# A two-layer hybrid streaming encoder: x loaded by feature tile behind the first weights, the bias table's copy moved, and finer waits in the mixer

## The edit

It has six parts. The transfers: the first weights go out first, then x in eight transfers with a semaphore each, the constants after the second. The bias table: its product goes to PSUM banks 6 and 7, its copy by ACT stands behind the first norm's root, and its store by POOL behind the first feed-forward half. The value product `v0`/`v1` does all matmuls with the high weights before it waits for the low ones, and the wait for both value tiles to be read out moves from ahead of the indexer's scores to ahead of branch B. The scores of branch C wait until VectorE has read the scores before (`s_read`), where they waited for the negated maximum (`bias_ready`). The first two tiles of `w_o` are computed together by `first_pair`, one merged feature tile after the other, where all eight were waited for. POOL's split of a branch's output goes by feature tile, its four copies first.

```diff
         @blk.sync
-            sp.dma_start(xT[:], d["x"]).then_inc(S["x_in"], 16)
-            sp.dma_start(cst[:], d["cst"]).then_inc(S["consts_in"], 16)
             sp.dma_start(gain[:], d["gains"]).then_inc(S["gain_in"], 16)
...
-            for f in range(NSLOT):
+            load(one("w_up", 0, 0), 2048, 0)
+            for k in range(2):
+                sp.dma_start(xT[:, k, :], d["x"][:, k, :]).then_inc(x_in[k], 16)
+            sp.dma_start(cst[:], d["cst"]).then_inc(S["consts_in"], 16)
+            for k in range(2, KD):
+                sp.dma_start(xT[:, k, :], d["x"][:, k, :]).then_inc(x_in[k], 16)
+            for f in range(1, NSLOT):
                 load(one("w_up", 0, f), 2048, f)
...
         @blk.gpsimd
-            pool.wait_ge(S["tab_sb"], 1)
-            pool.dma_start(d["t5"], topw_tab[0:H, :].unsqueeze(1).broadcast_to([H, P, NREL])).then_inc(S["table_out"], 16)
...
                 ffn(l, PC_A, CH_A)
+                if l == 0:
+                    pool.wait_ge(S["tab_sb"], 1)
+                    pool.dma_start(d["t5"], topw_tab[0:H, :].unsqueeze(1).broadcast_to([H, P, NREL])).then_inc(S["table_out"], 16)
...
                 def split(b, o, n):
-                    alone(pool)
-                    nc.gpsimd.tensor_copy(o_h[b][:], o).then_inc(S["split"], 1)
-                    pool.wait_ge(S["split"], l * 4 + n + 1)
-                    nc.gpsimd.tensor_tensor(o_l[b][:], o, o_h[b][:].bitcast(F32), ALU.subtract).then_inc(S["split"], 1)
+                    for k in range(4):
+                        alone(pool)
+                        nc.gpsimd.tensor_copy(o_h[b][:, k, :], o[:, k, :]).then_inc(S["split"], 1)
+                    for k in range(4):
+                        pool.wait_ge(S["split"], l * 16 + n + k + 1)
+                        nc.gpsimd.tensor_tensor(o_l[b][:, k, :], o[:, k, :], o_h[b][:, k, :].bitcast(F32), ALU.subtract).then_inc(S["split"], 1)
...
         @blk.tensor
-                last = mm(PS[0:H, c, 0:320], relb[0:32, :], onehot[0:32, 320 * c:320 * c + 320], start=True, stop=True)
+                last = mm(PS[0:H, 6 + c, 0:320], relb[0:32, :], onehot[0:32, 320 * c:320 * c + 320], start=True, stop=True)
             last.then_inc(S["tab_ps"], 1)
-            pe.wait_ge(S["tab_sb"], 1)
...
                     if k == KD + LAG - 2 and spread_at_end:
+                        pe.wait_ge(S["tab_sb"], 1)
                         spread(l, spread_at_end)
...
+                    pe.wait_ge(S["w_high"], l * PC_LAYER + PC_M + piece + 1)
+                    for s in range(5):
+                        for kk in range(2):
+                            k, n = 2 * i + kk, slice(512 * kk, 512 * kk + 512)
+                            for m, x in enumerate((uT_r, u_lm)):
+                                mm(PS[:, banks[s], :], tokens(x, k, s), w_h[:, n], start=k == 0 and m == 0, stop=False)
                     pe.wait_ge(S["w_low"], l * PC_LAYER + PC_M + piece + 1)
                     for s in range(5):
                         for kk in range(2):
                             k, n = 2 * i + kk, slice(512 * kk, 512 * kk + 512)
-                            for m, (x, w) in enumerate(((uT_r, w_h), (u_lm, w_h), (uT_r, w_l))):
-                                ins = mm(PS[:, banks[s], :], tokens(x, k, s), w[:, n], start=k == 0 and m == 0, stop=k == KD - 1 and m == 2)
+                            ins = mm(PS[:, banks[s], :], tokens(uT_r, k, s), w_l[:, n], start=False, stop=k == KD - 1)
...
                 pe.wait_ge(S["cache_in"], (l * N_CACHE + N_CACHE) * 16)
-                for name in ("v0", "v1"):
-                    pe.wait_ge(vacated[TILE[name] % 2], l * T_LAYER + turn_of(name) + 3)
...
-                for name in ("kB2", "kB3"):
+                for name in ("v0", "v1", "kB2", "kB3"):
                     pe.wait_ge(vacated[TILE[name] % 2], l * T_LAYER + turn_of(name) + 3)
                 branch_b(l)
...
                 pe.wait_ge(S["gate_out"], l * N_MERGE + N_MERGE + 1)
-                pe.wait_ge(S["merge_ready"], l * KD + KD)
-                for n in range(KD):
-                    split_tile(f"wo{n}", [merged_h[:, k, :] for k in range(KD)], [merged_l[:, k, :] for k in range(KD)], *OUT_PIECES[n][:2])
+                pe.wait_ge(S["br_out"], l * N_MERGE + N_MERGE + 1)
+                m_h, m_l = [merged_h[:, k, :] for k in range(KD)], [merged_l[:, k, :] for k in range(KD)]
+                for n in range(2):
+                    open_tile(l, TILE[f"wo{n}"] % 2, turn_of(f"wo{n}"))
+                first_pair(l, l * PC_LAYER + PC_M + PIECE_OF["wo0"],
+                           [ring_r[:, (ch + OUT_PIECES[n][0]) % NSLOT, OUT_PIECES[n][1]:OUT_PIECES[n][1] + 1024] for n in range(2)],
+                           m_h, m_l, ("merge_ready", l * KD), piece_m)
+                for n in range(2, KD):
+                    split_tile(f"wo{n}", m_h, m_l, *OUT_PIECES[n][:2])
...
-                        pe.wait_ge(S["bias_ready"], step_of(l, c, q))
+                        pe.wait_ge(S["s_read"], l * N_STEP + q)
...
         @blk.scalar
-            act.wait_ge(S["tab_ps"], 1)
-            A(topw_tab[0:H, :].rearrange("p (a b) -> p a b", a=2), PS[0:H, 0:2, 0:320], ACT.Copy).then_inc(S["tab_sb"], 1)
...
                 root(l, pre)
+                if l == 0 and v == 0:
+                    act.wait_ge(S["tab_ps"], 1)
+                    A(topw_tab[0:H, :].rearrange("p (a b) -> p a b", a=2), PS[0:H, 6:8, 0:320], ACT.Copy).then_inc(S["tab_sb"], 1)
...
         @blk.vector
-            dve.wait_ge(S["x_in"], 16)
-            dve.sem_inc(S["xnew"], 8)
             dve.wait_ge(S["gain_in"], 16)
             dve.wait_ge(S["consts_in"], 16)
...
-                        link(l, V.scalar_tensor_tensor(out=x, in0=PS[:, 0:2, 0:w], scalar=SCALE_C, in1=t5, op0=ALU.mult, op1=ALU.add))
+                        V.scalar_tensor_tensor(out=x, in0=PS[:, 0:2, 0:w], scalar=SCALE_C, in1=t5, op0=ALU.mult,
+                                               op1=ALU.add).then_inc(S["s_read"], 1)
+                        dve.wait_ge(S["s_read"], l * N_STEP + q + 1)
+                        alone(dve)
...
             for k in range(KD):
+                dve.wait_ge(x_in[k], 16)
+                alone(dve)
+                dve.sem_inc(S["xnew"], 1)
                 split_input(0, "pre_a", 0, k)
```

More of the change, by code:

```diff
@@ L256, in build @@
         S = {n: sem(n) for n in (
-            "consts_in", "x_in", "gain_in", "table_out", "table_in", "xnew", "hready", "sq_ready", "sq_used",
+            "consts_in", "gain_in", "table_out", "table_in", "xnew", "hready", "sq_ready", "sq_used",
             "root", "inv", "spread_first", "spread", "rstd_in", "yscaled", "cache_in", "rows_out", "y_out", "idx_done", "idx_rel", "idx_acc",
             "sel_ready", "lat_ready", "rope_step", "qr_ready", "dve_step", "act_step", "sb_done", "sb_soft",
-            "sb_sp_ready", "sb_cum", "sb_later", "sb_a_ready", "sb_pv", "sb_out", "s_done", "bias_ready", "probs_ready",
+            "sb_sp_ready", "sb_cum", "sb_later", "sb_a_ready", "sb_pv", "sb_out", "s_done", "s_read", "bias_ready", "probs_ready",
             "pt_done", "pt_copied", "pv_done", "rinv_ready", "norm_ready", "branch_out", "t5_in01", "t5_in2", "t5_in3", "t5s_in",
@@ L265, in build @@
         vacated = [sem("tile_vacated0"), sem("tile_vacated1")]
+        x_in = [sem(f"x_in{k}") for k in range(KD)]
         loaded = [sem(f"slot_loaded{i}") for i in range(NSLOT)]
@@ L527, in _ @@
                 pool.wait_ge(S["branch_out"], l * N_PAIR + 5 + 2)
-                split(0, qAn, 2)
+                split(0, qAn, 8)
                 for m in range(KD, 2 * KD):
@@ L654, in split_product, with first_pair @@
                 ins.then_inc(done[u] if last else S["half_read"], 1)
-            def first_pair(l, piece, w_l, x_h, x_l, h0, buf, before=None, spread_at_end=None):
+            def first_pair(l, piece, w_l, x_h, x_l, ready, buf, before=None, spread_at_end=None):
                 for k in range(KD + LAG):
@@ L662, in first_pair @@
                             before(k)
-                        pe.wait_ge(S["hready"], l * 24 + h0 + k + 1)
+                        pe.wait_ge(S[ready[0]], ready[1] + k + 1)
                         for g in range(2):
@@ L694, in ffn @@
                     open_tile(l, g, t0)
-                first_pair(l, l * PC_LAYER + p0, [ring_r[:, c0 % NSLOT, g * 1024:g * 1024 + 1024] for g in range(2)], u_h, u_lo, h0,
+                first_pair(l, l * PC_LAYER + p0, [ring_r[:, c0 % NSLOT, g * 1024:g * 1024 + 1024] for g in range(2)], u_h, u_lo, ("hready", l * 24 + h0),
                            piece_h, lambda k: square_sum(l, pre, k), pre)
@@ L739, in mixer @@
                     open_tile(l, g, T_M)
-                first_pair(l, l * PC_LAYER + PC_M, [ring_r[:, ch % NSLOT, g * 1024:g * 1024 + 1024] for g in range(2)], u_h, u_lo, 8,
```

(6 more changed lines are left out.)

## The computation

```python
def ffn_half(x, pre_g, w_up, w_down, post_g):
    h = rmsnorm(x, pre_g)
    gate, up = jnp.split(h @ w_up, 2, axis=-1)
    y = (jax.nn.silu(gate) * up) @ w_down
    return x + 0.5 * rmsnorm(y, post_g)

def mixer(x, l, past, P, rel_bias):
    ...
    u = rmsnorm(x, P['mix_pre_gain'][l])
    # u @ w_in is split into the parts of three branches and three gates
    ...
    # o_a: latent attention; o_b: stick-breaking attention;
    # o_c: an indexer's score selects keys, then attention over them with a bias by distance
    merged = (jax.nn.sigmoid(g_a) * (o_a.reshape(b, t, MIX_W) @ w_br[0])
              + jax.nn.sigmoid(g_b) * (o_b.reshape(b, t, MIX_W) @ w_br[1])
              + jax.nn.sigmoid(g_c) * (o_c.reshape(b, t, MIX_W) @ w_br[2]))
    y = merged @ P['w_o'][l]
    return x + rmsnorm(y, P['mix_post_gain'][l]), new_rows

# each layer: ffn_half, mixer, ffn_half
```

## Baseline

| | |
|---|---|
| median of 3 runs | 3166.37 us (3164.2 to 3168.84) |
| the profiled execution | 3163.76 us, its span 3161.2 us |
| mean granted TensorE clock | 0.979 of full |
| TensorE matmul (PE) busy | 2998.1 us, 95% |
| weight load (PEld) busy | 2757.1 us, 87% |
| VectorE (DVE) / ACT / POOL busy | 47% / 32% / 33% |
| bytes moved, mean rate | 252.44 MB, 80 GB/s |

### Its profile

The page is one execution under the profiler, slowest core; times in us unless marked ns, Lnnn a source line. Parts: engine busy times, 40 slices in busy tenths (PEclk is TensorE's granted clock), DMA queues, the critical chain, the costliest instruction groups (busy, mean ns, idle before and its releaser), DMA issues. The chain is left out here.

```text
span 3161.2 us, 53726 instructions
## 1 busy us (share of the span) xinstructions
PE 2998.1 (95%) x22966; PEld 2757.1 (87%) x22966; DVE 1484.6 (47%) x1645; ACT 1004.7 (32%) x1625; POOL 1052.9 (33%) x493
## 2 busy tenths in 40 slices
PE   8999979999999989999999999799999999899997
PEld 7999977956878989999999999769577889899997
DVE  4555132854355445553265541337543553555522
ACT  3222233363445232222232222332634442322221
POOL 3334423312232424334333343333031324334332
PEclk9999989999999999999999999899999999999998
DMA  6222232112111222222212222321021113122221
GB/s 184 80 93 69 86 110 100 58 46 68 45 57 64 83 93 94 80 85 74 108 67 80 93 74 74 112 103 63 29 78 41 64 61 113 66 93 82 78 83 65
DMA packets 43100, 252.44 MB, mean 80 GB/s; under 512 B 6049, under 2 KB 6145, under 8 KB 26817
## 3 DMA queue, kind: packets, MB, share of 16 engines
q1 hardware_dynamic: 37008, 232.63, 20.7%
q0 software_dynamic: 5840, 17.50, 2.1%
q10 hardware_dynamic: 96, 0.08, 0.0%
HBM read 234.33 MB, written 15.85 MB: 79 GB/s over the span
## 5 line engine op out<-in xcount | busy, mean ns | idle before, releaser
L428 POOL TENSOR_TENSOR ring_r<-ring,piece_h 128x1024 fp32r<-128x1024 f32 (+1 forms) x240 | 630.3, 2628 | 1015.1 <-ACT piece_h L1150 1015.1
L1150 ACT ACTIVATE piece_h<-ring 128x1024 fp32r<-128x1024 f32 (+1 forms) x240 | 275.0, 1147 | 1147.4 <-PE PS L652 1144.1
L428 POOL TENSOR_TENSOR ring_r<-ring,piece_m 128x1024 fp32r<-128x1024 f32 (+1 forms) x166 | 352.1, 2127 | 843.3 <-ACT piece_m L1150 843.1
L647 PE MATMUL PS<-uT_r,piece_h 128*128 128x272 f32 x2688 | 556.8, 289 | 3.9 <-ACT piece_h L1150 3.9
L647 PE MATMUL PS<-u_l,piece_h 128*128 128x272 f32 x2688 | 557.0, 288 | 0.0
L652 PE MATMUL PS<-uT_r,ring_r 128*128 128x272 f32 x3232 | 438.1, 288 | 0.0
L647 PEld LDWEIGHTS PS<-uT_r,piece_h 128*128 128x128 f32 x2688 | 421.8, 188 | 4.8 <-ACT piece_h L1150 4.8
L647 PEld LDWEIGHTS PS<-u_l,piece_h 128*128 128x128 f32 x2688 | 421.9, 188 | 0.0
L652 PEld LDWEIGHTS PS<-uT_r,ring_r 128*128 128x128 f32 x3232 | 417.5, 188 | 0.0
L647 PE MATMUL PS<-act_l,piece_h 128*128 128x272 f32 x1408 | 292.4, 290 | 0.0
L647 PE MATMUL PS<-act_h,piece_h 128*128 128x272 f32 x1408 | 291.7, 288 | 0.0
(11 more groups left out here) (245 smaller groups left out, 4473.9 us busy)
## 6 DMA issues: line engine op xcount, KB each, us to landing
ring<-in_w_up SPq DMA_DIRECT2D x88, 1024.0 KB, 4.8
ring<-in_w_dn SPq DMA_DIRECT2D x64, 704.0 KB, 4.1
ring<-in_w_mg SPq DMA_DIRECT2D x48, 768.0 KB, 4.3
ring<-in_w_in SPq DMA_DIRECT2D x22, 1024.0 KB, 4.8
ring<-in_w_out SPq DMA_DIRECT2D x8, 1024.0 KB, 5.2
x_spill<-xT SPq DMA_DIRECT2D x2, 2176.0 KB, 8.9
xT<-x_spill SPq DMA_DIRECT2D x2, 2176.0 KB, 9.0
ring<-in_w_vb SPq DMA_DIRECT2D x8, 512.0 KB, 3.3
```

Source lines behind the costliest of these rows:

```text
L428: nc.gpsimd.tensor_tensor(ring_r[:, ch[0] % NSLOT, at:at + n], w, hi, ALU.subtract).then_inc(S["w_low"], 1)
L647: mm(PS[:, 2 * u + b, 0:HALF], w, x[k][:, HALF * b:HALF * b + HALF], start=first and k == 0 and n == 0, stop=False)
L1150: A(buf[:, hs, 0:n], ring[:, ch % NSLOT, at:at + n], ACT.Copy).then_inc(S["w_high"], 1)
```

## Expected

The prediction took TensorE, busy for 95% of the span, as the bound. Gains of 7 (start), 10 (w_o), 11 (branch C), 3 (value tiles) and 0 us sum to 31, counted as 29: 3137 us, range 3128 to 3150.

## On the chip

Change in run time: -1.1%.

The changed kernel took 3132.14 us as the median of four runs (3130.65 to 3136.14), beside 3167.57 us for the kernel before on the same chip. The ratio is 0.9891, with a 95% interval from 0.988 to 0.9903: 31 to 38 us less. It was forecast at 3137 us.

A forecast was written before the change was run, and what follows sets the result against it.

The forecast's parts named there:

- value tiles' wait: Ahead of the indexer's scores: 6.1 us of waiting; first scores overlap the read-out, second pair still needs ScalarE; gain 3 us.
- start: Kernel start: with weights, two x tiles and constants sent first, first matmul near 10 us instead of 17.4; gain 7 us.
- w_o's first pair: Start of w_o in each layer: seven merged tiles are ready, so the new order fills TensorE's idle gap; gain 10 us.
- branch C's score wait: Branch C: scores waited 15.7 us for the negated maximum; they may now start after the PSUM read; gain 11 us.
- GpSimd's finer split: GpSimd's split of a branch's output in smaller pieces: off the path, gain 0 us.
- TensorE bounds the kernel: Whole kernel: TensorE is busy for 95% of the span, no matmul goes away, so the gain is idle time removed.
- The new order fills that gap: Start of w_o: seven merged tiles are ready by then, so the idle gap is filled, 4.3 us a layer.
- about 1 us more because the weight loads behind the gap ran slow: Start of w_o: a further gain of about 1 us a layer on top of 4.3 us, from slow weight loads.
- VectorE's heavy steps may keep a little: Branch C: VectorE may keep a little of the 15.7 us wait, so the gain was put at 11 us.
- The discount of 2 us: Whole kernel: of the 31 us summed, 29 are counted, since waits for ScalarE may grow a little.

## Review

### Why the prediction was right in its time and not in its terms

TensorE is busy for 95% of the span before the change, and the change takes idle time out of its queue. The time fell from 3167.57 to 3132.14 us, by 31 to 38 us. The forecast was 3137 us, and that it came so close is in part luck, as errors in both directions cancelled. The main cause, worth two fifths of it, is branch C, the indexed attention: its scores no longer wait until VectorE has formed the negated maximum, and GpSimd's split of a branch's output no longer blocks VectorE. With these two parts alone the kernel took 3151.5 us beside 3166.32 us, a ratio of 0.9957 where the whole change has 0.9891, and branch C shrank from 101.2 us on average to 94.4 us in each layer, over all traces that have both parts: 13.7 us of about 34. The value tiles' wait, the start and `w_o` brought the rest:

| part | forecast | from the stages of all traces, two layers |
|---|---|---|
| start | 7 | 5.7 (17.5 to 11.7) |
| w_o's first pair | 10 | 5.4 (66.5 to 63.8, twice) |
| branch C's score wait | 11 | 9.8 (101.2 to 96.3, twice) |
| GpSimd's finer split | 0 | 3.9 (96.3 to 94.4, twice) |
| value tiles' wait | 3 | 9.2 (281.8 to 277.2, twice) |
| sum | 31, counted as 29 | 34.0 |

Each stage time holds idle time and, in an amount that changes from trace to trace, matmuls at the lower clock. The ratios of the parts run alone add up as well: 0.0043 for branch C with the split, 0.0027 for the start, 0.0027 for the value tiles' wait and 0.0012 for `w_o` make 0.0109, and the whole change measured 0.0109; each of these is uncertain by about 0.001.

- **TensorE bounds the kernel, and its idle time is what the change is worth: right for three quarters.** The waits named in the forecast went away, and the time followed: of the 31.5 us between the two traces 23.9 us were idle time of TensorE. The other 7.6 us were matmuls that ran faster, the same 22966 of them at a mean granted clock of 0.982 instead of 0.979. Apart from 1 us a layer at `w_o`, the forecast had no term for that.
- **The start, 7 us: right mechanism, size off by 1.3 us.** The first matmul was put near 10 us and came at 11.5. The weights were with ScalarE at 6.1 us, but x's first high part came only at 9.3 us, and it needed VectorE's remainder after that, which took 1.40 us beside GpSimd's split of the weights where later ones took 0.77. The table load of 1.28 us that ScalarE now does behind the weights' arrival looks like the culprit and isn't: with that load done early x's first high part still came at 9.2 us, and the first matmul at 12.8 us, as VectorE's remainder then took 2.81 us beside GpSimd.
- **w_o, 10 us: mis-sized, it brought 5.4 us.** "The new order fills that gap" held, 5.3 us of idle time became 1.0 in each layer. What failed is that nothing was set against it, though the new order makes a wait of its own, and with it the further "about 1 us more because the weight loads behind the gap ran slow". Computed together, the two tiles ended together. ScalarE could split the third tile's weights and read out the first tile only after that, with no matmuls left to hide it, and TensorE stood idle for 1.93 us and then, in three of the four layers traced with this order, ran slow again. With tile 0 finished ahead of tile 1 this wait fell to 0.17 us and the stage from 64.2 and 62.6 us to 60.9 us.
- **Branch C's score wait, 11 us: 9.8 us, near by luck.** With this wait alone changed, the 15.7 us fell to 1.3, but 8.8 us turned up as waits of the gate and branch products for ScalarE and VectorE. "VectorE's heavy steps may keep a little" had the direction, but more than half was kept: TensorE's idle time in branch C fell by 2.9 us a layer, 5.8 us in all. The other 4 us are clock, which the forecast didn't count: 3.4 us of the stage ran at the lower clock in each layer, against 7.2 us on average with the old wait.
- **The finer split, 0 us because "off the path": wrong.** It brought 1.4 us a layer at the same clock, 2.8 us in all; the rest of the table's 3.9 us is clock. In one piece GpSimd's subtraction ran for 4.88 us, and VectorE's instruction on 128x2 elements beside it took 4.08 us instead of 0.17. The page SBUF — State Buffer of the Trainium skill, section Who interferes with whom, says that GpSimd and VectorE share a pair of ports, that whichever instruction comes first can hold it to its end, and that a `tensor_scalar` may need it; the trace agrees, as GpSimd's had begun 0.8 us earlier and both ended within 0.02 us of each other. In four pieces the same small instruction took 0.48 us.
- **The value tiles' wait, 3 us: the idle time nearly right, the clock left out; it brought about 9 us.** TensorE stood idle for 3.0 us a layer ahead of the indexer's scores, until both value tiles were read out. The forecast counted half of that as gain, since the second pair of scores would still wait for ScalarE. That wait is there and costs 1.0 us, so 2.0 us a layer are gained, 4.0 in all: in layers where the clock was never lowered, the stage from the value product to branch A took 278.3 us with the old wait and 276.3 without. The rest is clock. Over the ten layers with the old wait this stage ran at the lower clock for 7.8 us on average, over the six without for 2.3 us. Part of that may be chance, as one layer without the wait had 13.7 us of it, and one with the wait had none. Doing the high weights first brought nothing measurable: from the value product to the indexer's scores it was 28.6 us with and without it.
- **The discount of 2 us, from 31 to 29, for waits that may grow: they grew by more.** The gate and branch products waited 8.8 us longer, and the third tile of `w_o` 3.9 us in two layers. But these stand inside the sizes of the terms above, and the split and the value tiles brought about 10 us more than forecast. That three terms were too large and two too small is why the total was close.

### What to carry to other kernels

Where the matrix engine (TensorE) is the bound, look for its waits that name a consumer later than the last reader of the buffer, and wait for that reader alone. After merging tiles to hide one wait, look at what happens when they finish at the same moment: let the first end early, so that its read-out hides behind the second. Look for small VectorE instructions that take as long as the GpSimd instruction beside them; cutting the large one into pieces paid here, 1.4 us a layer, even though the pieces are slower in sum (5.72 us instead of 4.88).

### What the runs showed of the hardware

The same stage with the same code took times that differ by steps of about 1.5 us. From the value product to branch A the ten layers with the old wait took 278.3 to 284.3 us, though PE's work there is the same. The windows of the value product and of the indexer, with branch C's score wait alone changed (layer 0):

```profile
492.00:525.20 33.20, 30.21 (x125) 24.12 (x125) 0.00 (x0) 7.41 (x11) 10.50 (x5) 0.95 0.34 120
525.20:567.20 42.00, 41.77 (x257) 30.95 (x257) 22.20 (x32) 18.05 (x38) 10.98 (x10) 0.96 0.20 71
```

and of the kernel before:

```profile
491.00:522.70 31.70, 28.70 (x125) 22.97 (x125) 0.00 (x0) 7.41 (x11) 10.54 (x5) 1.00 0.37 125
522.70:563.20 40.50, 40.24 (x256) 29.67 (x256) 22.21 (x32) 18.05 (x38) 11.02 (x10) 1.00 0.21 74
```

Both traces have the same wait of 3.0 us at the end of the first window. In the kernel before the clock stayed at its higher level behind it; in the other matmuls ran at the lower one (1.2 instead of 2.4 GHz) for some 3 us, and for as long at the start of the first window, behind a gap of 2.1 us. Each such stretch costs 1.5 us: both windows are longer by that. In the five traces with this wait a slow stretch followed it in six of ten layers; without the wait none began at that place. Behind the wait of 1.93 us in `w_o` it came in three of four layers. So an idle gap of 1.9 to 3 us cost more than its length on average, and two single traces can differ by several us through this alone: the profiled pair gave 31.5 us where the medians gave 35.4. When a gap brings the slow stretch and when not wasn't settled.
